# An attention pipeline with one iteration less between scores and transposes, another order of its units, and a quarter of its copies on VectorE

## The chip, the cores and the metric

One core of a Trainium2 chip. The metric is the device time of one execution in microseconds, from start to end of the program. Engines are named as TensorE (PE in the profile, and PEld for its weight loads), VectorE (DVE), ScalarE (ACT), GpSimd (POOL) and SyncE (SP), which only sends the weight transfers here.

## The reference

Two transformer-like blocks run one after the other over 512 tokens of width 1024. The second block holds, among much else, a sparse attention mixer with 16 heads of width 64 in 4 key groups. For each query it adds three attention results, each with a gate: over compressed keys, over selected blocks of 64 keys, and over a sliding window of 512 keys.

```python
n_sel = min(SLC_TOP_N, ns)                       # ns = 512 / 64 = 8, so all blocks are selected
p_slc = masked_softmax(einsum(qb, k_sel), smask)          # smask: key position <= query position
p_win = masked_softmax(einsum(qb, k_win), window_mask)    # window of 512: causal too
o = g_cmp * o_cmp + g_slc * (p_slc @ v_sel) + g_win * (p_win @ v_win)
y = o @ w_out
```

(abridged). At 512 tokens both of the last two are plain causal attention, with keys and values of their own. That is the work of the stage that is changed: 16 heads x 2 kinds x 4 query blocks of 128, where query block i sees 128(i+1) keys.

## The kernel before, in words

The program is a list of stages, each a block with one instruction queue per engine, written out by hand and tied together by semaphores. The stage in question is `nsa_attention` (line 3087 on). Its work is cut into N = 64 units `(u, j, i)`: u is one of 8 pairs of heads, j the kind (selected or window), i the query block. Each unit treats two heads, e = 0 and 1. Per unit:

- scores: TensorE, two matmuls of 128(i+1) columns into banks 2(it%2)+e (line 3136), and two of a causal mask (line 3139)
- the maximum over both, negated: VectorE (line 3214)
- exponential with row sums: ScalarE, one per head, into `p`, three buffers (line 3187, shown as xT in the profile)
- reciprocal, gate, and scaling of `p`: VectorE (lines 3221 to 3226)
- transposes of 128x128 blocks: TensorE, into bank 4 + e, one set only (line 3149)
- copies of the transposed blocks into `pT`, two buffers (shown as ln_gb): ScalarE (line 3181)
- products with the values, added up in bank 6 + u%2 over the 8 units of a pair of heads: TensorE (line 3165)

Once per 8 units TensorE also adds the compressed attention (line 3159), ScalarE copies the finished bank as a high part (line 3193) and VectorE forms the low part (line 3231). The output weights come in four slabs that are split in the same way: `S.hi` on ScalarE (line 201) and `S.lo` on VectorE (line 205), which waits for `S.hi`; two of the four are split inside the loop. After the loop TensorE multiplies by the output weights (line 394).

The loop is software pipelined. All engines run over an iteration count `it`, and each piece of work takes the unit `n = it - offset`. The order within an iteration is, before the change:

- TensorE: scores and mask of it, transposes of it-3, products of it-4
- ScalarE: copies of it-3, exponentials of it, high part of it-5, `S.hi` at it = 20 and 36
- VectorE: maximum of it, scaling of it-1, low part of it-6, `S.lo` at it = 22 and 38

Waits that matter: scores of it wait for the exponentials of it-2 (their bank); the transposes of n for the scaling of n and the copies of n-1; the products of n for the copies of n; the copies of n for the products of n-2.

Of the kernel before, what the change touches and what calls it, by code (L numbers as in the profile page):

```python
# [20 lines left out]
ACT = mybir.ActivationFunctionType  # L21
AX = mybir.AxisListType

P = 128
# [19 lines left out]
NH = 16  # L44
# [194 lines left out]
class Program:  # L239
# [2847 lines left out]
    def nsa_attention(self, m):  # L3087
# [4 lines left out]
        nc, ps, W = self.nc, self.ps, self.W  # L3092
        with self.new_stage() as ctx:
# [6 lines left out]
            st = sb(ctx, "na_st", [P, 4, 8])  # L3100
            causal = sb(ctx, "na_causal", [P, P])
            cb, ib = (sb(ctx, "na_" + n, [P, P], mybir.dt.bfloat16) for n in ("cb", "ib"))
            loaded, masked, s_done, maxed, exped, scaled, t_done, t_out, pv_done, hi_out, lo_out, \
                hi_done, lo_done, w_read, y_done, centred, own = self.sems(
                    "na", "loaded", "masked", "s_done", "maxed", "exped", "scaled", "t_done", "t_out",
                    "pv_done", "hi_out", "lo_out", "hi_done", "lo_done", "w_read", "y_done", "centred", "own")
            units = [(u, j, i) for u in range(NH // 2) for j in range(2) for i in (3, 2, 1, 0)]
            N, PAIR = len(units), 8
            S = Split(W, nc, ws, self.n_no, [2048] * 4, hi_done, lo_done, [(w_read, q + 1) for q in range(4)])
            self.n_ln += 1  # L3110
            block = ctx.enter_context(nc.Block())

            def banks_free(pe):
                def free(t):

                    if t == 0:
                        pe.wait_ge(exped, 2 * N)
                        pe.wait_ge(lo_out, KD - 1)
                    elif t == 2:
                        pe.wait_ge(t_out, 2 * N)  # L3120
                    elif t == 3:
                        pe.wait_ge(lo_out, KD)
                return free

            @block.tensor
            def _(pe):
                pe.wait_ge(masked, 2)
                for it in range(N + 4):
                    if it < N:
                        u, j, i = units[it]  # L3130
                        nk = P * (i + 1)
                        if it >= 2:
                            pe.wait_ge(exped, 2 * (it - 1))
                        for e in range(2):
                            r = slice(64 * e, 64 * e + 64)
                            nc.tensor.matmul(ps[:, 2 * (it % 2) + e, 0:nk], qT[r, u, P * i:P * (i + 1)],
                                             kd[r, j, u // 2, 0:nk], start=True, stop=False)
                        for e in range(2):
                            ins = nc.tensor.matmul(ps[:, 2 * (it % 2) + e, P * i:nk], ib[:], cb[:], start=False, stop=True)
                        ins.then_inc(s_done, 1)  # L3140
                    n = it - 3
                    if 0 <= n < N:
                        i = units[n][2]
                        for e in range(2):
                            pe.wait_ge(scaled, 2 * n + e + 1)
                            if n:
                                pe.wait_ge(t_out, 2 * n + e - 1)
                            for b in range(i + 1):
                                ins = nc.tensor.transpose(ps[:, 4 + e, P * b:P * (b + 1)], p[:, n % 3, e, P * b:P * (b + 1)],
                                                          self.ident[:])  # L3150
                            ins.then_inc(t_done, 1)
                    n = it - 4
                    if n >= 0:
                        u, j, i = units[n]
                        bank = 6 + u % 2
                        if n % PAIR == 0:
                            if u >= 2:
                                pe.wait_ge(lo_out, u - 1)
                            nc.tensor.matmul(ps[:, bank, :], vc[:, u // 2, P * (u % 2):P * (u % 2) + P], pcT[:, :, u // 2, :],
                                             start=True, stop=False)  # L3160
                        pe.wait_ge(t_out, 2 * n + 2)
                        c = 256 * j + 64 * (u // 2)
                        for b in range(i + 1):
                            for e in range(2):
                                ins = nc.tensor.matmul(ps[64 * e:64 * e + 64, bank, P * i:P * (i + 1)], vsw[:, b, c:c + 64],
                                                       pT[:, n % 2, e, P * b:P * (b + 1)], start=False, stop=(n % PAIR == PAIR - 1 and b == i))
                        ins.then_inc(pv_done, 1)
                self.tm_product3(pe, S, 0, 4, (oh, ol), w_read, y_done, banks_free(pe))

            @block.scalar  # L3170
            def _(act):
                act.dma_start(causal[:], self.const(2, "causal")).then_inc(loaded, 16)
                for it in range(N + 6):
                    n = it - 3
                    if 0 <= n < N:
                        nk = P * (units[n][2] + 1)
                        if n >= 2:
                            act.wait_ge(pv_done, n - 1)
                        for e in range(2):
                            act.wait_ge(t_done, 2 * n + e + 1)  # L3180
                            nc.scalar.copy(pT[:, n % 2, e, 0:nk], ps[:, 4 + e, 0:nk]).then_inc(t_out, 1)
                    if it < N:
                        i, s = units[it][2], it % 2
                        nk = P * (i + 1)
                        act.wait_ge(maxed, it + 1)
                        for e in range(2):
                            nc.scalar.activation(p[:, it % 3, e, 0:nk], ps[:, 2 * s + e, 0:nk], ACT.Exp, bias=st[:, it % 4, e:e + 1],
                                                 accum_out=st[:, it % 4, 2 + e:3 + e]).then_inc(exped, 1)
                    n = it - 5
                    if n >= 0 and n % PAIR == PAIR - 1:  # L3190
                        u = n // PAIR
                        act.wait_ge(pv_done, n + 1)
                        nc.scalar.copy(oh[:, u].bitcast(F32R), ps[:, 6 + u % 2, :]).then_inc(hi_out, 1)
                    if it in (20, 36):
                        S.hi(act, it // 16 - 1)
                S.hi(act, 2)
                S.hi(act, 3)
                act.preload_act_table_set("natural_log_exp_and_others")
                self.squares(act, qT[:, 0:2].rearrange("p a c -> p (a c)"), centred)

            @block.vector
            def _(dve):
# [3 lines left out]
                dve.wait_ge(loaded, 16)  # L3206
                V.tensor_copy(cb[:], causal[:]).then_inc(masked, 1)
                link(V.memset(self.lst[:], 0.0))
                for it in range(N + 7):
                    if it < N:  # L3210
                        i = units[it][2]
                        s, nk = it % 2, P * (i + 1)
                        dve.wait_ge(s_done, it + 1)
                        V.tensor_reduce(st[:, it % 4, 0:2], ps[:, 2 * s:2 * s + 2, 0:nk], AX.X, ALU.max, negate=True)\
                            .then_inc(maxed, 1)
                    n = it - 1
                    if 0 <= n < N:
                        u, j, i = units[n]
                        q, nk = st[:, n % 4], P * (i + 1)
                        dve.wait_ge(exped, 2 * n + 2)  # L3220
                        link(V.reciprocal(q[:, 4:6], q[:, 2:4]))
                        link(V.tensor_tensor(q[:, 6:8], q[:, 4:6],
                                             gates[:, i, 6 * u:6 * u + 6].rearrange("p (e c) -> p c e", c=3)[:, 1 + j], ALU.mult))
                        for e in range(2):
                            x = p[:, n % 3, e, 0:nk]
                            V.tensor_scalar(x, x, q[:, 6 + e:7 + e], None, ALU.mult).then_inc(scaled, 1)
                    n = it - 6
                    if n >= 0 and n % PAIR == PAIR - 1:
                        u = n // PAIR
                        dve.wait_ge(hi_out, u + 1)  # L3230
                        V.tensor_tensor(ol[:, u].bitcast(F32R), ps[:, 6 + u % 2, :], oh[:, u], ALU.subtract).then_inc(lo_out, 1)
                    if it in (22, 38):
                        S.lo(dve, it // 16 - 1)
                S.lo(dve, 2)
                S.lo(dve, 3)
# [50 lines left out]
```

## Time and profile before

| what | value |
|---|---|
| median of 3 runs | 2206.68 us (2201.05 to 2206.68) |
| profiled execution, its own time | 2206.68 us |
| its span, first to last instruction | 2204.8 us |
| mean granted TensorE clock, share of 2.4 GHz | 0.946 |
| TensorE busy over the span | 2011.4 us (91%) |
| the attention stage | 1689.4 to 1844.3 us |
| in it, busy: TensorE, VectorE, ScalarE | 153.0, 117.2, 123.8 us |

The span is the time between the first and the last instruction on the core's engines; the run's time has about 2 us around it. Busy time of TensorE is modelled for the ends of its matmuls, so neighbouring batches overlap in the profile, and the distance between their starts is what one costs in the queue.

### The profile page before, as it was taken

Reading aid. Unit: us, or ns where it says so; the run is one execution under the profiler, and the core shown is the slowest. Engines: PE = TensorE matmul, PEld = TensorE weight load, DVE = VectorE, ACT = ScalarE, POOL = GpSimd, SP = SyncE. Lnnn points to the kernel's source line nnn. Section 1 sums busy time; section 2 is a strip of 40 time slices with the busy share of each in tenths; the row PEclk is TensorE's granted clock in tenths of the full one; section 3 lists DMA queues with packets and bytes.
Section 4 is the critical chain, followed back from the end, with each engine's and each line's share of the span. In section 5 each row is a group of like instructions: output and inputs, shape, how many; then the busy total and the mean of one; then the engine's idle time right before and its main releaser. Section 6 shows DMA issues by size and latency. Waiting matters only on the chain. (4 is left out here: it accounts for less than half of the span.)

```text
span 2204.8 us, 29780 instructions
## 1 busy us (share of the span) xinstructions
PE 2011.4 (91%) x11992; PEld 1678.4 (76%) x11992; DVE 1354.0 (61%) x1896; ACT 957.8 (43%) x1403; POOL 156.0 (7%) x206
## 2 busy tenths in 40 slices
PE   5999997988999899899997999969997999799996
PEld 5888887877999788687676888847895667588884
DVE  7874454526555444632438999864405774799996
ACT  5653335321111000433437777732113884577773
POOL 3442000000000000000012000200000000100020
PEclk9999998998999999999997999979896999899998
DMA  7433111214222132231144999942240001299992
GB/s 216 113 70 105 58 58 63 93 49 97 96 96 77 60 112 78 83 96 58 43 139 160 406 382 386 386 126 63 77 139 22 21 21 53 80 382 389 388 387 121
DMA packets 161736, 322.39 MB, mean 146 GB/s; under 512 B 30096, under 2 KB 98384, under 8 KB 161600
## 3 DMA queue, kind: packets, MB, share of 16 engines
q1 hardware_dynamic: 133872, 282.92, 36.7%
q0 software_dynamic: 11488, 31.28, 4.4%
q10 hardware_dynamic: 16240, 6.29, 1.1%
q8 instruction: 96, 1.57, 0.3%
q14 instruction: 40, 0.33, 0.0%
HBM read 299.41 MB, written 17.89 MB: 144 GB/s over the span
## 5 line engine op out<-in xcount | busy, mean ns | idle before, releaser
L2289 PE MATMUL ps<-m_ws,m_xbT 128*128 128x512 f32 x1344 | 314.5, 390 | 0.0
L2289 PEld LDWEIGHTS ps<-m_ws,m_xbT 128*128 128x128 f32 x1344 | 251.8, 188 | 52.2
L2520 DVE TENSOR_TENSOR m_ws<-ring,m_ws 128x2048 fp32r<-128x2048 f32 x112 | 256.1, 2290 | 25.9 <-ACT m_ws L2369 15.0
L1630 PE MATMUL ps<-ffT,ff_ws 128*128 128x264 f32 (+1 forms) x1056 | 241.6, 324 | 4.4 <-DVE ff_ws L433 4.4
L2369 ACT CAST m_ws<-ring 128x2048 fp32r<-128x2048 f32 x112 | 213.0, 1906 | 35.2 <-PE ps L2331 30.3
L1630 PEld LDWEIGHTS ps<-ffT,ff_ws 128*128 128x128 f32 x1056 | 176.8, 190 | 20.2 <-DVE ff_ws L433 4.5
L1630 PE MATMUL ps<-ffT_lo,ff_ws 128*128 128x264 f32 (+1 forms) x528 | 170.3, 323 | 0.0
L2331 PE MATMUL ps<-m_ws,m_hT 128*128 128x512 f32 x672 | 168.8, 401 | 0.0
L2517 DVE TENSOR_TENSOR m_ws<-ring,m_ws 128x2048 fp32r<-128x2048 f32 x56 | 128.2, 2289 | 23.6 <-ACT m_ws L2367 23.4
L2331 PEld LDWEIGHTS ps<-m_ws,m_hT 128*128 128x128 f32 x672 | 123.3, 190 | 24.0
L2367 ACT CAST m_ws<-ring 128x2048 fp32r<-128x2048 f32 x56 | 107.0, 1910 | 49.4 <-PE ps L2289 35.3
L460 PE MATMUL ps<-fd_ws,fd_xs 128*128 128x512 f32 x528 | 121.9, 394 | 6.7 <-DVE fd_xs L433 6.7
L460 PEld LDWEIGHTS ps<-fd_ws,fd_xs 128*128 128x128 f32 x528 | 100.5, 191 | 28.1 <-DVE fd_xs L433 7.1
L1656 ACT COPY ff_a<-ps 128x528 f32<-128x528 f32 x22 | 13.3, 603 | 228.3 <-PE ps L1630 228.3
L1305 PE MATMUL ps<-hT,mx_ws 128*128 128x264 f32 x512 | 104.3, 296 | 8.4 <-PEq L265 5.4
L1630 PEld LDWEIGHTS ps<-ffT_lo,ff_ws 128*128 128x128 f32 x528 | 100.7, 191 | 8.2
L379 PE MATMUL ps<-nxh,np_ws 128*128 128x512 f32 x256 | 87.5, 416 | 5.9 <-DVE np_ws L205 5.9
L1305 PEld LDWEIGHTS ps<-hT,mx_ws 128*128 128x128 f32 x512 | 83.1, 195 | 9.1 <-DVE mx_ws L205 5.6
L205 DVE TENSOR_TENSOR mx_ws<-ring,mx_ws 128x2048 fp32r<-128x2048 f32 x25 | 57.2, 2291 | 50.2 <-ACT mx_ws L201 50.1
L205 DVE TENSOR_TENSOR gp_ws<-ring,gp_ws 128x2048 fp32r<-128x2048 f32 (+1 forms) x17 | 37.0, 2175 | 79.8 <-ACT gp_ws L201 79.7
L796 PE MATMUL ps<-hT,mx_ws 128*128 128x264 f32 x384 | 75.7, 293 | 4.2 <-ACT qkT L872 3.7
L429 DVE CAST ff_ws<-ring 128x2048 fp32r<-128x2048 f32 x22 | 26.9, 1224 | 84.8 <-PE ps L1630 76.0
(538 smaller groups left out, 4145.0 us busy)
## 6 DMA issues: line engine op xcount, KB each, us to landing
ring<-in_moe_w_gate SPq DMA_DIRECT2D x112, 512.0 KB, 5.4
ring<-in_moe_w_up SPq DMA_DIRECT2D x112, 512.0 KB, 7.3
ring<-in_moe_w_down SPq DMA_DIRECT2D x56, 1024.0 KB, 7.8
ring<-in_w_up SPq DMA_DIRECT2D x22, 1024.0 KB, 5.1
ring<-in_w_in SPq DMA_DIRECT2D x16, 1024.0 KB, 6.9
ring<-in_gla_w_in SPq DMA_DIRECT2D x12, 1024.0 KB, 5.2
ring<-in_w_down SPq DMA_DIRECT2D x11, 1024.0 KB, 5.1
ring<-in_nsa_w_in SPq DMA_DIRECT2D x10, 1024.0 KB, 7.9
```

Of the source, the lines that this page charges most:

```text
L205: self.nc.vector.tensor_tensor(self.part(q, 1), self.W.slot(self.slabs[q])[:, 0:self.sizes[q]], self.ws[:, q % self.slots, 0, 0:self.sizes ...
L379: ins = self.nc.tensor.matmul(out, w[a][:, k, col:col + m], x[b][:, k].bitcast(F32R), start=(k == 0 and a == b), stop=(k == n - 1 and a == 1))
L460: ins = self.nc.tensor.matmul(self.ps[:, 2 * t + hf, :], xs[:, i % 2, a, kk, P * t:P * (t + 1)].bitcast(F32R), w[b][:, kk, hf * 512:hf * 5 ...
L796: ins = nc.tensor.matmul(ps[:, b + hf, 0:HALF], w[wa][:, k, (i % 2) * P:(i % 2) * P + P], (hT, hlo)[xa][:, k, a:e].bitcast(F32R), start=(k ...
L1305: ins = nc.tensor.matmul(ps[:, 6 + hf, 0:HALF], wt[wa][:, k, (i % 2) * P:(i % 2) * P + P], (hT, hlo)[xa][:, k, a:e].bitcast(F32R), start=( ...
L1630: ins = nc.tensor.matmul(ps[:, bank, 0:b - a], w[j][:, k, s * P:(s + 1) * P], x[l][:, k, a:b], start=(k == 0 and j == l), stop=(k == KD - ...
L2289: ins = nc.tensor.matmul(ps[:, it % 2, :], xbT[:, blk % 2, a, 4 * half + k, :].bitcast(F32R), v[b][:, k, :], start=(half == 0 and k == 0 a ...
L2331: ins = nc.tensor.matmul(ps[:, 3 + 2 * (blk % 2) + hf, :], hT[:, u % 2, a, P * k:P * (k + 1)].bitcast(F32R), v[b][:, k, 512 * hf:512 * hf ...
L2367: nc.scalar.copy(part(q, 0), x).then_inc(hi_done, 1)
L2369: nc.scalar.copy(part(q, 0).rearrange("p (k j w) -> p j k w", k=4, j=2), x.rearrange("p (j k w) -> p j k w", k=4, j=2)).then_inc(hi_done, 1)
L2517: ins = V.tensor_tensor(part(q, 1), x, ws[:, q % SPLITS, 0], ALU.subtract)
L2520: ins = V.tensor_tensor(o, x.rearrange("p (j k w) -> p j k w", k=4, j=2), x0, ALU.subtract)
```

## The change

All of it is in `nsa_attention`.

- The units of a group of four come as i = 0, 3, 1, 2 instead of 3, 2, 1, 0.
- TensorE transposes unit it-2 (before: it-3) and multiplies unit it-3 (before: it-4).
- ScalarE runs the exponentials of it first, then the copies of it-2. The exponentials get a wait for the transposes of it-3, whose buffer they overwrite.
- For units with i = 2 or 3 the copy of the second head (e = 1) moves from ScalarE to VectorE, at the end of VectorE's iteration, after the scaling of it-1.
- The one semaphore for copies becomes three (even copies, odd by ScalarE, odd by VectorE). The transposes of n wait for all copies of n-1 before the first head, where before each head waited for its own.
- Low parts come one iteration earlier, and `S.lo` at it = 20 and 36 instead of 22 and 38; `S.hi` stays at 20 and 36.

```diff
@@ -3100,15 +3100,26 @@
             st = sb(ctx, "na_st", [P, 4, 8])
             causal = sb(ctx, "na_causal", [P, P])
             cb, ib = (sb(ctx, "na_" + n, [P, P], mybir.dt.bfloat16) for n in ("cb", "ib"))
-            loaded, masked, s_done, maxed, exped, scaled, t_done, t_out, pv_done, hi_out, lo_out, \
+            loaded, masked, s_done, maxed, exped, scaled, t_done, even_out, odd_out_act, odd_out_dve, pv_done, o_done, hi_out, lo_out, \
                 hi_done, lo_done, w_read, y_done, centred, own = self.sems(
-                    "na", "loaded", "masked", "s_done", "maxed", "exped", "scaled", "t_done", "t_out",
-                    "pv_done", "hi_out", "lo_out", "hi_done", "lo_done", "w_read", "y_done", "centred", "own")
-            units = [(u, j, i) for u in range(NH // 2) for j in range(2) for i in (3, 2, 1, 0)]
+                    "na", "loaded", "masked", "s_done", "maxed", "exped", "scaled", "t_done", "even_out", "odd_out_act", "odd_out_dve",
+                    "pv_done", "o_done", "hi_out", "lo_out", "hi_done", "lo_done", "w_read", "y_done", "centred", "own")
+            units = [(u, j, i) for u in range(NH // 2) for j in range(2) for i in (0, 3, 1, 2)]
             N, PAIR = len(units), 8
+
+            by_dve = [i >= 2 for u, j, i in units]
+            n_dve = [sum(by_dve[:n]) for n in range(N + 1)]
             S = Split(W, nc, ws, self.n_no, [2048] * 4, hi_done, lo_done, [(w_read, q + 1) for q in range(4)])
             self.n_ln += 1
             block = ctx.enter_context(nc.Block())
+
+            def transposes_out(eng, n):
+
+                eng.wait_ge(even_out, n)
+                if n - n_dve[n]:
+                    eng.wait_ge(odd_out_act, n - n_dve[n])
+                if n_dve[n]:
+                    eng.wait_ge(odd_out_dve, n_dve[n])
 
             def banks_free(pe):
                 def free(t):
@@ -3117,7 +3128,7 @@
                         pe.wait_ge(exped, 2 * N)
                         pe.wait_ge(lo_out, KD - 1)
                     elif t == 2:
-                        pe.wait_ge(t_out, 2 * N)
+                        transposes_out(pe, N)
                     elif t == 3:
                         pe.wait_ge(lo_out, KD)
                 return free
@@ -3125,7 +3136,7 @@
             @block.tensor
             def _(pe):
                 pe.wait_ge(masked, 2)
-                for it in range(N + 4):
+                for it in range(N + 3):
                     if it < N:
                         u, j, i = units[it]
                         nk = P * (i + 1)
@@ -3138,18 +3149,18 @@
                         for e in range(2):
                             ins = nc.tensor.matmul(ps[:, 2 * (it % 2) + e, P * i:nk], ib[:], cb[:], start=False, stop=True)
                         ins.then_inc(s_done, 1)
-                    n = it - 3
+                    n = it - 2
                     if 0 <= n < N:
                         i = units[n][2]
+                        if n:
+                            transposes_out(pe, n)
                         for e in range(2):
                             pe.wait_ge(scaled, 2 * n + e + 1)
-                            if n:
-                                pe.wait_ge(t_out, 2 * n + e - 1)
                             for b in range(i + 1):
                                 ins = nc.tensor.transpose(ps[:, 4 + e, P * b:P * (b + 1)], p[:, n % 3, e, P * b:P * (b + 1)],
                                                           self.ident[:])
                             ins.then_inc(t_done, 1)
-                    n = it - 4
+                    n = it - 3
                     if n >= 0:
                         u, j, i = units[n]
                         bank = 6 + u % 2
@@ -3158,7 +3169,7 @@
                                 pe.wait_ge(lo_out, u - 1)
                             nc.tensor.matmul(ps[:, bank, :], vc[:, u // 2, P * (u % 2):P * (u % 2) + P], pcT[:, :, u // 2, :],
                                              start=True, stop=False)
-                        pe.wait_ge(t_out, 2 * n + 2)
+                        transposes_out(pe, n + 1)
                         c = 256 * j + 64 * (u // 2)
                         for b in range(i + 1):
                             for e in range(2):
@@ -3170,23 +3181,25 @@
             @block.scalar
             def _(act):
                 act.dma_start(causal[:], self.const(2, "causal")).then_inc(loaded, 16)
-                for it in range(N + 6):
-                    n = it - 3
+                for it in range(N + 5):
+                    if it < N:
+                        i, s = units[it][2], it % 2
+                        nk = P * (i + 1)
+                        act.wait_ge(maxed, it + 1)
+                        if it >= 3:
+                            act.wait_ge(t_done, 2 * (it - 2))
+                        for e in range(2):
+                            nc.scalar.activation(p[:, it % 3, e, 0:nk], ps[:, 2 * s + e, 0:nk], ACT.Exp, bias=st[:, it % 4, e:e + 1],
+                                                 accum_out=st[:, it % 4, 2 + e:3 + e]).then_inc(exped, 1)
+                    n = it - 2
                     if 0 <= n < N:
                         nk = P * (units[n][2] + 1)
                         if n >= 2:
                             act.wait_ge(pv_done, n - 1)
-                        for e in range(2):
+                        for e in range(1 if by_dve[n] else 2):
                             act.wait_ge(t_done, 2 * n + e + 1)
-                            nc.scalar.copy(pT[:, n % 2, e, 0:nk], ps[:, 4 + e, 0:nk]).then_inc(t_out, 1)
-                    if it < N:
-                        i, s = units[it][2], it % 2
-                        nk = P * (i + 1)
-                        act.wait_ge(maxed, it + 1)
-                        for e in range(2):
-                            nc.scalar.activation(p[:, it % 3, e, 0:nk], ps[:, 2 * s + e, 0:nk], ACT.Exp, bias=st[:, it % 4, e:e + 1],
-                                                 accum_out=st[:, it % 4, 2 + e:3 + e]).then_inc(exped, 1)
-                    n = it - 5
+                            nc.scalar.copy(pT[:, n % 2, e, 0:nk], ps[:, 4 + e, 0:nk]).then_inc(odd_out_act if e else even_out, 1)
+                    n = it - 4
                     if n >= 0 and n % PAIR == PAIR - 1:
                         u = n // PAIR
                         act.wait_ge(pv_done, n + 1)
@@ -3206,7 +3219,7 @@
                 dve.wait_ge(loaded, 16)
                 V.tensor_copy(cb[:], causal[:]).then_inc(masked, 1)
                 link(V.memset(self.lst[:], 0.0))
-                for it in range(N + 7):
+                for it in range(N + 6):
                     if it < N:
                         i = units[it][2]
                         s, nk = it % 2, P * (i + 1)
@@ -3224,12 +3237,19 @@
                         for e in range(2):
                             x = p[:, n % 3, e, 0:nk]
                             V.tensor_scalar(x, x, q[:, 6 + e:7 + e], None, ALU.mult).then_inc(scaled, 1)
-                    n = it - 6
+                    n = it - 2
+                    if 0 <= n < N and by_dve[n]:
+                        nk = P * (units[n][2] + 1)
+                        if n >= 2:
+                            dve.wait_ge(pv_done, n - 1)
+                        dve.wait_ge(t_done, 2 * n + 2)
+                        V.tensor_copy(pT[:, n % 2, 1, 0:nk], ps[:, 5, 0:nk]).then_inc(odd_out_dve, 1)
+                    n = it - 5
                     if n >= 0 and n % PAIR == PAIR - 1:
                         u = n // PAIR
                         dve.wait_ge(hi_out, u + 1)
                         V.tensor_tensor(ol[:, u].bitcast(F32R), ps[:, 6 + u % 2, :], oh[:, u], ALU.subtract).then_inc(lo_out, 1)
-                    if it in (22, 38):
+                    if it in (20, 36):
                         S.lo(dve, it // 16 - 1)
                 S.lo(dve, 2)
                 S.lo(dve, 3)
```

## Rows read from the trace of the kernel before

**Rows 1.** Stretches, the stage: length, PE, PEld, DVE, ACT, POOL busy, clock, DMA, GB/s.

```profile
1689.40:1844.30 154.90, 152.98 (x1360) 95.55 (x1360) 117.22 (x330) 123.78 (x393) 0.00 (x0) 0.97 0.05 15
```

**Rows 2.** Timeline of TensorE, one group (start, duration, instructions merged).

```profile
1764.73 1.13 PE L3136 MATMUL ps<-nkd,nqT 64*128 64x512 f32 x4
1765.79 0.28 PE L3139 MATMUL ps<-na_cb,na_ib 128*128 128x128 bf16 x2
...
1766.66 1.09 PE L3165 MATMUL ps<-ln_gb,nvsw 128*64 128x128 f32 x16
1767.69 0.92 PE L3136 MATMUL ps<-nkd,nqT 64*128 64x384 f32 x4
1768.54 0.28 PE L3139 MATMUL ps<-na_cb,na_ib 128*128 128x128 bf16 x2
1768.66 0.61 PE L3149 MATMUL ps<-ident,xT 128*128 128x128 f32 x4
1769.20 0.88 PE L3165 MATMUL ps<-ln_gb,nvsw 128*64 128x128 f32 x12
1770.00 0.70 PE L3136 MATMUL ps<-nkd,nqT 64*128 64x256 f32 x4
...
1770.76 0.39 PE L3149 MATMUL ps<-ident,xT 128*128 128x128 f32 x2
1771.08 0.66 PE L3165 MATMUL ps<-ln_gb,nvsw 128*64 128x128 f32 x8
...
1773.55 1.13 PE L3136 MATMUL ps<-nkd,nqT 64*128 64x512 f32 x4
```

**Rows 3.** Waits from 1700 to 1840 us (total us, times, longest us).

```profile
PE ps L3136 <- ACT xT L3187: 0.7, 4, 0.2
```

**Rows 4.** Timeline of TensorE, score starts of units 4 and 60.

```profile
1698.92 1.13 PE L3136 MATMUL ps<-nkd,nqT 64*128 64x512 f32 x4
...
1829.67 1.13 PE L3136 MATMUL ps<-nkd,nqT 64*128 64x512 f32 x4
```

**Rows 5.** Timeline of VectorE, in brackets the idle time before.

```profile
1768.86 0.96 DVE L3214 TENSOR_REDUCE na_st<-ps 128x2 f32<-128x768 f32 x1 [0.74 <-PE ps L3139]
...
1771.57 0.16 DVE L3221 RECIPROCAL na_st<-na_st 128x2 f32<-128x2 f32 x1
...
1772.62 0.42 DVE L3214 TENSOR_REDUCE na_st<-ps 128x2 f32<-128x256 f32 x1
```

**Rows 6.** Groups by shape, the stage (busy us, mean ns | idle before).

```profile
L3187 ACT ACTIVATE xT<-ps,na_st 128x512 f32<-128x512 f32 x32 | 21.7, 684 | 8.1 <-DVE na_st L3214 7.9
L3214 DVE TENSOR_REDUCE na_st<-ps 128x2 f32<-128x1024 f32 x16 | 19.6, 1224 | 12.7 <-PE ps L3139 12.7
L3187 ACT ACTIVATE xT<-ps,na_st 128x384 f32<-128x384 f32 x32 | 18.5, 586 | 0.8
L3181 ACT COPY ln_gb<-ps 128x512 f32<-128x512 f32 x32 | 17.3, 590 | 1.6 <-PE ps L3149 1.6
L3181 ACT COPY ln_gb<-ps 128x384 f32<-128x384 f32 x32 | 13.8, 485 | 7.2 <-PE ps L3149 7.2
L205 DVE TENSOR_TENSOR na_ws<-ring,na_ws 128x2048 fp32r<-128x2048 f32 x2 | 4.6, 2285 | 0.0
L201 ACT CAST na_ws<-ring 128x2048 fp32r<-128x2048 f32 x2 | 3.8, 1916 | 0.0
```

**Rows 7.** Groups by shape, VectorE over the whole span.

```profile
L2656 DVE COPY ln_gb<-ps 128x1024 f32<-128x1024 f32 x10 | 12.2, 1218 | 0.0
```

**Rows 8.** Timeline of the stage's last units, ScalarE and TensorE.

```profile
1840.60 0.89 ACT L3181 COPY ln_gb<-ps 128x384 f32<-128x384 f32 x2
...
1841.65 0.66 PE L3149 MATMUL ps<-ident,xT 128*128 128x128 f32 x4
```

**Rows 9.** Timeline of TensorE in an earlier stage.

```profile
288.43 0.36 PE L1305 MATMUL ps<-hT,mx_ws 128*128 128x264 f32 x1 [1.93 <-ACT gT L1341]
```

**Rows 10.** Table of stretches, the same place, columns as in rows 1.

```profile
288.00:292.00 4.00, 3.57 (x16) 3.35 (x17) 0.29 (x1) 0.55 (x3) 0.00 (x0) 0.64 0.00 0
```

## Prediction

> **What bounds the kernel now.** The change touches one stage, so I read that stage first. The table of stretches [rows 1] shows what the stage is: it lasts 154.9 us of the span, TensorE is busy for 153.0 of them, ScalarE for 123.8, VectorE for 117.2. A busy TensorE can hide waits, so the second view is the timeline of TensorE alone for one group of four units [rows 2]. The reader is to see that every batch starts where the one before it stops issuing: scores, mask, transposes, products, scores again, and 8.82 us from one 512-column score to the next (1764.73 to 1773.55). The third view, the waits [rows 3], agrees: for the score matmuls TensorE waited 0.7 us for an exponential in 140 us. So TensorE's own issue is the bound, and the queues of ScalarE and VectorE have slack behind it. The group that starts at 1698.92 and the one at 1829.67 [rows 4] are 14 groups apart: 130.75 us, against 14 x 8.82 = 123.5. The 7.3 us above are what comes on top of the four units: seven compressed products of line 3159 (at most 7.3 / 7 = 1.04 us each) and two weight slabs. That is all a better overlap can win in the middle of the stage, and TensorE does the same matmuls afterwards.
>
> The Trainium skill says otherwise (Perfetto Trace Analysis, section Identifying the Most-Contended Engine): headroom of TensorE is to be read from the busy share of its weight loads. By that rule the 95.6 us of weight loads in 154.9 leave room for a large gain. The starts in [rows 2] leave none that this change reaches, and the sum goes by them.
>
> **The change, part by part.** Notation: unit k is the one whose scores TensorE issues in iteration k. Units of a group come as i = 0, 3, 1, 2 instead of 3, 2, 1, 0, so odd k are the wide ones (k = 1 has i = 3 and 512 columns, k = 3 has i = 2 and 384).
>
> *Work.* No matmul, exponential or maximum is added. 32 copies (odd half, i = 3 and 2, 16 each of 128x512 and 128x384) go from ScalarE to VectorE. ScalarE is relieved of 16 x (0.590 + 0.485) = 17.2 us [rows 6]. VectorE has no such copy here; the nearest is 128x1024 out of the same memory in 1.218 us [rows 7], so 128x512 is about 0.61 to 0.69 (half of it, and half plus a fixed part); I take 0.69 and 0.55. Bounds: 0.48, if the copy ran as fast as the narrower ScalarE one, and 0.75 for a slower form; neither matters as long as VectorE is not the last to arrive, which is worked out below. VectorE gets 16 x 1.24 = 20 us, and has 154.9 - 117.2 = 37.7 us free.
>
> *Waits.* Transposes move one iteration nearer (it-3 to it-2), products too (it-4 to it-3), and on ScalarE the exponential of k now stands ahead of the copy of k-2. The transposes of unit k-1, issued in iteration k+1, need the copies of unit k-2 (their bank). That copy stands on ScalarE behind the exponential of k, which needs the maximum of k, which needs the scores of k. Before the change the copy that the transposes needed stood behind the exponential of k-1 and the chain had a whole iteration more. So the new chain runs from the mask of k through maximum, exponential and copy to transposes k-1, then products k-2 and the scores of k+2, and it closes every two iterations.
>
> Its length for odd k, each step from a row. Mask start to maximum start: 1768.54 to 1768.86, 0.32 [rows 2, 5]. Maximum: 1.23 or 0.96 [rows 5, 6]. To the exponential: taken as 0.03. Two exponentials: 2 x 0.684 = 1.37 or 2 x 0.586 = 1.17 [rows 6]; starts are a trifle closer than durations, so I take 1.34 and 1.14. One copy: 0.485 (k = 1 copies i = 2) or 0.590 (k = 3 copies i = 3). Copy to transposes: 1840.60 + 0.89 = 1841.49 to 1841.65, 0.16 [rows 8]. That is 3.57 for k = 1 and 3.20 for k = 3, up to the first transpose. Then TensorE's slots [rows 2]. After k = 1: transposes i = 0, 0.32 (1770.76 to 1771.08); products i = 2, 0.80 (1769.20 to 1770.00); scores of 384, 0.85 (1767.69 to 1768.54): 1.97. After k = 3: transposes i = 1, 0.54; products i = 3, 1.03; scores of 512, 1.06: 2.63. Sum over a group: 3.57 + 1.97 + 3.20 + 2.63 = 11.37 us, where TensorE's own issue needs 8.82. TensorE has two stalls per group, 2.55 together, about 1.4 after k = 1 and 1.2 after k = 3. With 0.05 us more at the restart I take 11.42. For even k the maxima and exponentials are of 128 and 256 columns and there is no stall.
>
> *VectorE beside it.* Its odd copy stands behind the scaling of unit k-1. For k = 3: 0.32 + 0.96 (maximum) + at most 1.05 (reciprocal to the end of scaling, 1771.57 to 1772.62, for a wider unit [rows 5]) + 0.69 + 0.16 = 3.18 against 3.20 on ScalarE. So VectorE is hidden behind ScalarE's copy, by little; without that cover each 0.1 us more of the copy costs 0.1 x 16 = 1.6 us.
>
> *The slabs.* The low-part split (2.285 us on VectorE [rows 6]) moves from iterations 22 and 38 to 20 and 36; the high-part cast on ScalarE (1.916 us) stays at 20 and 36. VectorE's iteration 20 therefore ends in a wait for a cast that stands behind an exponential and two copies of the same iteration. Queued behind it on VectorE is the maximum of unit 21 (512 columns, an odd k), and behind that the chain. Counting from the mask of k = 1: the mask of k = 3 comes at 3.57 + 1.97 = 5.5, ScalarE's copy after it ends at 5.5 + 3.0 = 8.6; the exponentials and two copies of k = 4 are narrower than those of the rows (2 x 0.586 + 2 x 0.485 = 2.1; I take 1.9), so 10.5; the cast ends at 12.4, the split at 14.7; the maximum could have started at 11.37 + 0.32 = 11.7. That is 3.0 us twice, 6.1 us. Bounds: nothing, if the cast were early, and 2 x 4.2.
>
> *What the stalls absorb.* The product of line 3159 comes after the transposes of a k = 3 iteration, inside the stall of 1.2 us; at 1.04 at most it fits. So the 7.3 us above the floor go away.
>
> *Head and tail.* The first unit is narrow, which is cheap, but the chain holds from k = 1 on: one stall of k = 1 and k = 3 falls ahead of unit 4, partly hidden since no transposes stand in the queue yet. I take 0.7 of their 2.6 us. At the tail, from the score start of unit 60 to the end: before 1844.3 - 1829.67 = 14.6 [rows 1, 4]; after, 4.4 to the mask of 61, 5.5 to that of 63, then 3.2 of chain and 3.9 of the last transposes and products: 17.0, so 2.4 more. Together 3.
>
> *Clock.* The whole stage runs at 2.4 GHz but for its first microseconds (0.97 [rows 1]). An earlier stage shows the price of idleness: after 1.93 us without a matmul the granted clock fell to 0.64 in the next four microseconds [rows 9, 10]. The two slab stalls are 3.0 + 1.4 = 4.4 us, so I expect a fall there, about 1 us each: 2.
>
> **The sum.** Middle: 14 x 11.42 + 6.1 = 166.0, against 130.75: +35.2. Head and tail +3, clock +2: +40.2 us. The profiled execution took 2206.68 us (span 2204.8), the same as the median of the three, so the forecast is 2247 us.
>
> **Rivals.**
>
> *Not slower.* TensorE stays the bound: the copy of k-2 is never late. It decides if the chain of 11.37 shrinks below 8.82, by 2.5 us a group, as it would if VectorE's share and the earlier exponential freed ScalarE by more than the queue order costs. For it: ScalarE's 17 us relief. Against it: the order of ScalarE's queue is in the code, and each step has its row. The time: 1 us of slab waits and some 2 of drain saved, 2204; a gain over 0.3% (6.6 us) would need nearly all of the 7.3 us.
>
> *Half the stalls.* One of the two odd units is covered, as a step overlaps more than its row shows: +20, 2227.
>
> *The clock drops for good.* The stalls of 1.2 to 1.4 us, two in 11.4, could put TensorE at 1.2 GHz for much of the stage. For it: the fall after 1.93 us. Against it: my ordinary stalls are shorter, and TensorE works some 78% of the time. Price: TensorE's slots in the chain, 1.97 + 2.63 = 4.6, double; if half of the stage is at the low level, 2.3 x 14 = 32 more: 2279. The Trainium skill (TensorE: Matmul & The Clock Gate, section HAM oscillation) describes a kernel that falls back in every one of its waits; by that rule this rival is the case of the slab stalls at least.
>
> **How the numbers follow.** Chances: forecast 0.73, its own range 2236 to 2256 (slab term 0 to 8, steps 0.1 us off in a chain run 14 times); clock 0.09; half the stalls 0.05; not slower 0.13. The range 2224 to 2262 leaves out the not-slower case, the clock case at its full price and some of the rest. A measurement of this kernel tells about 0.3% from no change: slower by more 0.86, within 0.11, faster 0.03.
>
> **What the profile will show.** Right: about 11.4 us between score starts of 512 columns; TensorE waiting before the transposes (line of the transposes) for a ScalarE copy, some 30 times, 1.0 to 1.4 us each; the maximum no longer the longest waiter; two waits of VectorE for the slab cast with 4 us of idle TensorE behind each; VectorE copies near 0.69 and 0.55. Wrong: a period near 8.8; transposes released by VectorE's copy; a granted clock well below 0.95 in the stage. What would make it wrong: a step of the chain that is not there, above all the copy's place behind the exponential.

## The result, and the profile after

The changed kernel takes 2241.62 us (median of 4 runs, 2237.32 to 2246.29) against 2203.86 us (4 runs). The ratio is 1.0173, with a 95% interval of 1.0142 to 1.0203: slower by 1.7%. The forecast was 2247 us, 40.2 us above the 2206.68 us that it started from. Measured are 37.8 us above a median that a fourth run has lowered to 2203.86; so 2247 is 5.4 us too high, 2.4 by its sum and 2.8 by its starting point.

The difference lies in the attention stage. From its first score to the first matmul with the output weights it took 154.88 us before (1689.44 to 1844.32) and takes 192.68 us now (1686.74 to 1879.42): 37.8 us more. The table of stretches of the changed kernel (columns as in [rows 1]) shows the whole stage and its middle:

```profile
1686.70:1879.40 192.70, 162.43 (x1360) 98.71 (x1360) 135.19 (x362) 106.49 (x361) 0.00 (x0) 0.95 0.04 12
1699.50:1865.70 166.20, 139.43 (x1192) 85.30 (x1190) 118.76 (x318) 94.15 (x319) 0.00 (x0) 0.97 0.04 14
```

TensorE has the same 1360 matmuls, but 30 us in which it does nothing; VectorE has 18 us more work and ScalarE 17 us less, as the 32 copies have moved. No engine is busy for the whole stage, so the limit should be a chain of waits that runs across engines. The waits of the changed kernel from 1700 to 1866 us (total us, times, longest us; the transposes are line 3160, ScalarE's copies 3201, the exponentials 3192, the maximum 3227):

```profile
ACT xT L3192 <- DVE na_st L3227: 70.6, 29, 3.8
DVE na_st L3227 <- PE ps L3150: 40.3, 33, 3.0
...
PE ps L3160 <- ACT ln_gb L3201: 26.5, 21, 3.9
```

Where [rows 3] had 0.7 us of waits for TensorE, there are now 26.5 before the transposes, in 21 stalls, all on a ScalarE copy. The three lines are one loop: the maximum waits for the mask, the exponential for the maximum, the transposes for the copy. The timeline shows one turn of it, k = 1 of a group (the unit with 512 columns), from the mask on (start, duration, in brackets the idle time before):

```profile
1711.77 0.28 PE L3150 MATMUL ps<-na_cb,na_ib 128*128 128x128 bf16 x2
...
1712.10 1.23 DVE L3227 TENSOR_REDUCE na_st<-ps 128x2 f32<-128x1024 f32 x1 [1.89 <-PE ps L3150]
...
1713.36 0.69 ACT L3192 ACTIVATE xT<-ps,na_st 128x512 f32<-128x512 f32 x1 [2.83 <-DVE na_st L3227]
...
1714.04 0.68 ACT L3192 ACTIVATE xT<-ps,na_st 128x512 f32<-128x512 f32 x1
...
1714.70 0.47 ACT L3201 COPY ln_gb<-ps 128x384 f32<-128x384 f32 x1
...
1715.22 0.44 PE L3160 MATMUL ps<-ident,xT 128*128 128x128 f32 x2 [1.07 <-ACT ln_gb L3201]
```

It takes 0.33 us to the start of the maximum, 1.26 to the first exponential, 1.34 for the two exponentials, 0.47 for the copy and 0.05 to the transposes, 3.45 us in all. The turn for k = 3 goes from 1706.02 to 1709.10, 3.08 us. The input of the transposes had been ready since its scaling ended (1714.10); they waited only for the bank that the copy reads. The group, 8.82 us in [rows 2], takes 11.22 (1699.49 to 1710.71).

The two weight slabs stand out. Two of the fifteen distances between 512-column scores are 15.82 and 15.59 us instead of 11.22. In the first of them, the mask at 1745.44 is that of the 512-column unit, and the maximum at 1748.61 is the one that waits for it:

```profile
1744.44 1.93 ACT L201 CAST na_ws<-ring 128x2048 fp32r<-128x2048 f32 x1
1745.44 0.28 PE L3150 MATMUL ps<-na_cb,na_ib 128*128 128x128 bf16 x2
...
1746.40 2.29 DVE L205 TENSOR_TENSOR na_ws<-ring,na_ws 128x2048 fp32r<-128x2048 f32 x1 [1.55 <-ACT na_ws L201]
...
1748.61 1.22 DVE L3227 TENSOR_REDUCE na_st<-ps 128x2 f32<-128x1024 f32 x1
...
1751.73 0.69 PE L3160 MATMUL ps<-ident,xT 128*128 128x128 f32 x2 [3.90 <-ACT ln_gb L3201]
...
1753.83 1.65 PE L3147 MATMUL ps<-nkd,nqT 64*128 64x384 f32 x4
```

The low-part split waits 1.55 us for the cast and runs 2.29 us. The maximum behind it starts 3.17 us after its mask, 2.8 more than the usual 0.33, and TensorE idles 3.90 us where it idles 1.07 elsewhere. The score of 384 columns after the stall takes 1.65 us in place of 0.92 in [rows 2], and the granted clock is 0.50 of 2.4 GHz, that is 1.2 GHz. The table of stretches there:

```profile
1750.00:1752.00 2.00, 0.27 (x2) 0.28 (x2) 1.89 (x8) 1.97 (x6) 0.00 (x0) 0.55 0.92 350
1752.00:1754.00 2.00, 2.00 (x16) 1.34 (x17) 0.86 (x2) 1.05 (x6) 0.00 (x0) 0.50 0.36 141
```

So a slab costs 2.8 us of lateness, and the rest of its longer distance, 1.8 and 1.5 us, comes with the slow clock: 9.0 us for both slabs.

### The profile page after: what moved, and what is told of

The parts are those of the page before. It is cut to its first block and busy times, and to the rows that moved or that the text cites. A ratio compares the mean times of both kernels' runs of the same rounds, so it can differ in the third digit from the quotient of the medians.

```text
span 2240.5 us, 29936 instructions
## 1 busy us (share of the span) xinstructions
PE 2018.3 (90%) x11992; PEld 1680.6 (75%) x11992; DVE 1373.8 (61%) x1928; ACT 940.0 (42%) x1371; POOL 156.1 (7%) x206
## 5 line engine op out<-in xcount | busy, mean ns | idle before, releaser
L1305 PE MATMUL ps<-hT,mx_ws 128*128 128x264 f32 x512 | 103.8, 295 | 8.4 <-PEq L265 5.4
L1656 ACT COPY ff_a<-ps 128x528 f32<-128x528 f32 x22 | 13.2, 601 | 228.3 <-PE ps L1630 228.3
L3192 ACT ACTIVATE xT<-ps,na_st 128x128 f32<-128x128 f32 (+3 forms) x128 | 66.3, 523 | 86.2 <-DVE na_st L3227 84.7
L3227 DVE TENSOR_REDUCE na_st<-ps 128x2 f32<-128x256 f32 (+1 forms) x64 | 52.6, 821 | 47.0 <-PE ps L3150 46.9
```

The lines of the kernel that those rows point to most:

```text
L1305: ins = nc.tensor.matmul(ps[:, 6 + hf, 0:HALF], wt[wa][:, k, (i % 2) * P:(i % 2) * P + P], (hT, hlo)[xa][:, k, a:e].bitcast(F32R), start=( ...
```

## The experiments

Each kernel was timed in three rounds beside the kernel before, whose median was 2201.62 to 2203.99 us in these rounds; the changed kernel stood in a round of its own (2203.86 for the kernel before), so that 2 us between kernels of different rounds tell nothing. "Period" is the usual distance between 512-column scores of one profiled run, and where the compressed product of line 3159 shows, the distance with it stands behind a stroke (before: 8.82 / 9.69); "stage" is its length as above (before: 154.9, changed: 192.7). The cuts of code are abridged: `...` stands for lines left out, and the words behind it or behind `#` are added. In the names, b_ is an edit on the kernel before, a_ one on the changed kernel, c_ and d_ are mixtures.

| kernel | median us | ratio, 95% interval | period | stage |
|---|---|---|---|---|
| b_expfirst | 2231.95 | 1.0130 (1.0113 to 1.0148) | 10.50 / 11.27 | 183.6 |
| b_distance2 | 2211.23 | 1.0045 (1.0028 to 1.0062) | 9.65 / 10.08 | 165.1 |
| b_slabearly | 2213.06 | 1.0038 (1.0025 to 1.0052) | 8.83 / 9.69 | 164.4 |
| b_unitorder | 2206.94 | 1.0011 (0.9999 to 1.0024) | 8.82 / 9.69 | 157.3 |
| d_orderdve | 2219.48 | 1.0068 (1.0052 to 1.0085) | 9.53 / 10.2 | 169.9 |
| a_copiesfirst | 2234.27 | 1.0144 (1.0127 to 1.0162) | 10.75 | 185.4 |
| a_slabback | 2238.78 | 1.0162 (1.0145 to 1.0179) | 11.22 | 187.4 |
| a_distance3 | 2251.94 | 1.0236 (1.0218 to 1.0254) | 11.28 / 12.14 | 205.9 |
| a_allact | 2262.33 | 1.0279 (1.0262 to 1.0296) | 12.12 | 210.5 |
| a_unitsback | 2246.25 | 1.0198 (1.0181 to 1.0215) | 11.02 / 11.87 | 200.1 |
| c_mixed | 2211.82 | 1.0043 (1.0026 to 1.0059) | 9.03 / 9.80 | 163.7 |

### One edit alone, on the kernel before

**b_expfirst**, the exponentials ahead of the copies.

```diff
 for it in range(N + 6):
+    if it < N:
+        act.wait_ge(maxed, it + 1)
+        if it >= 3:
+            act.wait_ge(t_done, 2 * (it - 2))
+        ...   exponentials of it
     n = it - 3
     if 0 <= n < N:
         ...   copies of n
-    if it < N:
-        ...   exponentials of it
```

> The kernel before with one edit: on ScalarE the exponentials of unit k stand ahead of the copies of k-3 (with the wait for the transposes of k-3 that this needs). Distances, order of units and engines of the copies stay. Theory A (the queue order makes the chain mask, maximum, exponential, copy, next transposes; the distance does not enter it): the period of a group goes from 8.8 to about 10.7 us, the run to about 2204 + 15 x 1.9 = 2232. Theory B (the distance of two iterations is what costs): no change within 0.3%, about 2204.

2231.95, 30 us more than the kernel before in the same rounds: as theory A had it, and theory B falls. But the waits show that half of the loop is another one than expected (transposes are line 3149 here, exponentials 3181, copies 3190):

```profile
ACT xT L3181 <- PE ps L3149: 21.2, 21, 2.3
...
PE ps L3149 <- ACT ln_gb L3190: 9.9, 24, 1.4
```

The exponential of k overwrites the buffer of unit k-3, whose transposes at this distance are of the same iteration. Standing ahead of the copies, the exponentials wait for them 21 times. For the unit with 128 columns, say, the transposes start at 1717.20 and the exponential at 1718.37, after 1.14 us of waiting. The forecast of 10.7 us for the period (10.50 measured) was right with a chain that left this wait out, and that is in part luck.

**b_distance2**, the shorter distances alone.

```diff
-    n = it - 3      # transposes (TensorE), copies (ScalarE)
+    n = it - 2
-    n = it - 4      # products
+    n = it - 3
+    if it >= 3:     # ahead of the exponentials
+        act.wait_ge(t_done, 2 * (it - 2))
```

> The kernel before with the other edit alone: transposes of k-2 and products of k-3 in iteration k, ScalarE's copies of k-2 still ahead of the exponentials of k. Theory A: the copies are in time, only the scaling of the wide unit is 0.3 us late once a group, so a period of about 9.1 and some us for the slabs, about 2209. Theory B: 30 us or more, about 2235 to 2240.

The added wait is met already when it is reached, since ScalarE's copies ahead of it need the same transposes. 2211.23: near theory A, and at least 24 us short of theory B. The cost is in front of the transposes again, but released by VectorE's scaling ("PEld ps L3149 <- DVE xT L3228: 10.1, 22, 1.5" in its waits). It comes at two places of a group and not at one as expected: from mask to transposes it takes 0.46 us (1703.76 to 1704.22) and 0.50 us (1725.32 to 1725.82), where it takes 0.12 without a wait in [rows 2]. The second place is there only in groups without a compressed product. So the period is 9.65 and not 9.1.

**b_slabearly**, only the low-part splits at 20 and 36.

```diff
-    if it in (22, 38):
+    if it in (20, 36):
         S.lo(dve, it // 16 - 1)
```

> The kernel before with the low-part splits at iterations 20 and 36 alone. Theory A: VectorE waits in iteration 20 for the cast that stands behind ScalarE's exponentials, the next maximum comes 4.6 us late and, with the slack of some 1 us that the before order has, TensorE stalls 3 to 3.6 us: twice that is 6 to 7 us, about 2208. Rival: the slack covers it, 2202.

2213.06, 9 us above the kernel before in the same rounds (2203.99), where theory A had 6 to 7. The timeline and the stretches (columns as above) show the parts of the first slab:

```profile
1740.50 2.29 DVE L205 TENSOR_TENSOR na_ws<-ring,na_ws 128x2048 fp32r<-128x2048 f32 x1 [3.00 <-ACT na_ws L201]
...
1744.98 0.80 PE L3136 MATMUL ps<-nkd,nqT 64*128 64x128 f32 x4 [2.93 <-ACT xT L3187]
```

```profile
1745.00:1752.00 7.00, 7.00 (x34) 4.44 (x36) 4.40 (x13) 3.60 (x14) 0.00 (x0) 0.54 0.25 98
```

TensorE idles 2.93 us, about what was expected, and then works 7 us at a granted clock of 0.54. From the end of the stall to the next score of 384 columns it takes 7.82 us (1744.98 to 1752.80) for batches that take 4.85 without a stall: 3.0 us. The second slab has the same stall of 2.93 us, and the same batches take 6.44 us (1788.05 to 1794.49): 1.6 us. The expectation left the clock out, and this is the rest of the loss.

**b_unitorder**, only `for i in (0, 3, 1, 2)`.

> The kernel before with the units of a group in the order i = 0, 3, 1, 2 alone. Theory A: TensorE is the bound in either order, 8.8 a group, no change within 0.3%, 2200 to 2204. Rival (the order by itself makes a wide unit late): 2208 or more.

2206.94 lies between the two theories' figures, but the kernel before had 2203.99 in the same rounds, and the ratio's interval reaches 1: no change that can be told, as theory A says. The period is the same to 0.01 us. The profiled stage is 2.4 us longer, 1.5 of them in the four groups around the slabs.

**d_orderdve**, order of the units and odd copies on VectorE, with the distances, ScalarE's order and the slabs as before.

> Of the change only the order of the units, the odd copies on VectorE and their semaphores; distances, copies ahead of the exponentials and slabs at 22 and 38 as before. Theory A: ScalarE's copies are in time; VectorE's odd copy for i = 2 stands behind the scaling of an i = 3 unit and, with 0.26 us to TensorE, comes 2.9 us after the mask where TensorE covers 2.4, so 0.5 us a group, a period of 9.3 and about 2210. Rival (it relieves ScalarE, which waits behind nothing then): no slower than before, 2202.

2219.48, 15.5 us above the kernel before in the same rounds: theory A in direction, twice its size. The period is 9.53 and not 9.3, and the compressed product and the slabs add to it. The transposes wait for VectorE's copy:

```profile
1713.54 0.55 DVE L3246 COPY ln_gb<-ps 128x384 f32<-128x384 f32 x1
...
1714.35 0.41 PE L3160 MATMUL ps<-ident,xT 128*128 128x128 f32 x2 [0.33 <-DVE ln_gb L3246]
```

As the order alone costs nothing that can be told, what slows this kernel is VectorE's copies behind the scaling, while ScalarE's copies are in time. The new semaphores came with them and were not tried by themselves.

### One edit undone, on the changed kernel

**a_copiesfirst**, ScalarE's copies of k-2 ahead of the exponentials of k again.

```diff
+    n = it - 2
+    ...   copies of n
     if it < N:
         ...   exponentials of it
-    n = it - 2
-    ...   copies of n
```

> The changed kernel with ScalarE's order back: copies of k-2 ahead of the exponentials of k. Theory A: ScalarE is no longer last; now VectorE's odd copy, which stands behind the scaling of k-1, is: 2.87 and 2.89 us from the mask against 2.21 and 2.01 that TensorE covers, so stalls of 0.7 and 0.9 us released by VectorE, a period near 10.4, 14 us less than the changed kernel, about 2228. Theory B: no change from 2242. If VectorE's copies cost nothing, 2204 plus the slabs' 9.

2234.27, 7 us below the changed kernel (the profiled stage is 7.3 us shorter) where 14 were expected. The releaser changes as theory A says:

```profile
PE ps L3160 <- DVE ln_gb L3246: 18.1, 18, 3.6
```

Both turns are 3.06 us from the mask (1705.76 to 1708.82, 1710.81 to 1713.87), not 2.87 and 2.89. The difference is the last step: VectorE's copies end at 1708.56 and 1713.61, and TensorE starts 0.26 us later, where it starts 0.05 after ScalarE's in the changed kernel.

**a_slabback**, the splits at 22 and 38.

> The changed kernel with the low-part splits of the slabs back at iterations 22 and 38. The two groups with a slab took 4.6 and 4.4 us more than the others in the changed kernel, with the clock at 1.2 GHz for part of it. Theory A: the split then delays a maximum by about 1.2 us instead of 2.8 and the clock stays up, so 6 to 7 us less, about 2235. Rival: VectorE loses the 2.3 us wherever the split stands, no change.

2238.78, with an interval that overlaps that of the change. The profile tells more: the stage is 5.3 us shorter (187.4), and where the slabs made two groups of 15.82 and 15.59 us there is one of 12.12 at the first slab and two of 12.33 and 12.28 at the second. The rival falls by this one profile; the times alone can't decide it. The clock did not stay up altogether: both slabs leave a stall of 1.80 us, and after the second one the granted clock was 0.56 and 0.58 for 4 us (1806 to 1810).

**a_distance3**, the distances of before.

> The changed kernel with the distances of before (transposes of k-3, products and copies one later), all else as changed: exponentials first, odd copies on VectorE, new order of units, early slabs. Theory A (queue order): the copy that the transposes of k-2 need still stands behind the exponential of k, so the chain is as long as before the edit: 3.5 + 2.2 and 2.9 + 2.4, a period of about 11.1, a run within 5 us of the changed kernel's 2242. Theory B (distance): back to 8.8 a group, about 2210.

2251.94: theory B falls once more, and theory A's size is missed, as the kernel gets 10 us slower (the stage 13.2). The chain itself is nearly as long as theory A says (11.1): 11.28 us without a compressed product, 11.22 in the change. Of the 13.2 us, 6.4 are the seven groups with a product. The product comes one iteration later now, behind the second stall (transposes at 1723.94 after 0.92 us idle, product at 1724.84). In the change it comes ahead of the second stall (product at 1740.69, transposes at 1742.77). So it is hidden no longer, and the group takes 12.14. Some 5 us are head and tail of the longer pipeline, and 1.4 the two slabs.

The exponentials wait for transposes here as in b_expfirst ("ACT xT L3192 <- PE ps L3160: 27.3, 22, 2.1" in the waits). It is the largest number that the edit brings, and it costs next to nothing: the groups that have this wait and no product are 0.06 us longer than those of the change.

**a_allact**, no copy on VectorE.

```diff
-    by_dve = [i >= 2 for u, j, i in units]
+    by_dve = [False for u, j, i in units]
```

> The changed kernel with all copies on ScalarE. Theory A: the chain holds two copies in place of one for the wide units, 0.39 and 0.48 us more, so a period of 11.2 + 0.87 = 12.1 and a run of 2242 + 13 = 2255. Rival (VectorE's copies cost more than they relieve): 2242 or less.

The period is 12.12, as worked out, with a compressed product or without. The run is 7 us above the expectation. Three groups without a slab take 12.85, 13.32 and 13.23 us, and in each of them the clock falls. The first of them:

```profile
1730.90 0.41 PE L3160 MATMUL ps<-ident,xT 128*128 128x128 f32 x2 [1.49 <-ACT ln_gb L3201]
...
1732.04 1.53 PE L3147 MATMUL ps<-nkd,nqT 64*128 64x384 f32 x4
```

The score takes 1.53 us in place of 0.92, and the granted clock is 0.55 and 0.59 in the four microseconds from 1732. The same stands at 1772 to 1776 (0.79, 0.50) and 1850 to 1854 (0.92, 0.50), each time after the stall of 1.49 us. That is 3 us of the 7. Inside the change, then, VectorE's copies save 20 us, 13 of them by the period: they take one copy out of the chain. It is in the chain only because the transposes wait for both copies before the first head; that new rule by itself was not tried.

**a_unitsback**, the old order of units.

> The changed kernel with the units of a group in the old order i = 3, 2, 1, 0. Theory A: the worse of the two chains (iterations with i = 3 and i = 1) sums to 10.6 to 10.8, half a microsecond less than the 11.2 of the new order, where both wide units fall into one chain: about 8 us less, 2234. Rival (the new order evens out the load and so helps): more than 2242.

2246.25, so the expectation of 2234 is wrong. The ratios' intervals of this kernel and of the change overlap, but the profiled stage is 7.4 us longer, which speaks for the rival. The group without a compressed product is shorter, as expected, but by 0.2 us (11.02) and not by half a microsecond; the last to release is now in part VectorE's copy (6.6 us of waits, 9 times), at 0.26 us to TensorE. The group with a product takes 11.87, as the product falls outside the stalls, and the two slab groups take 17.73 and 17.08 us, 3.4 more than in the change.

### What is left with three parts undone

**c_mixed**: copies first, all on ScalarE, slabs back; distance and unit order as changed.

> The changed kernel with copies ahead of the exponentials, all copies on ScalarE and the slabs back at 22 and 38; what is left of the change is the distance of two and the order of the units. Theory A: no copy is late; what remains is the scaling of the narrow units, about 0.1 us late at two places of a group now that VectorE to TensorE has shown 0.26 us from end to start; period 8.8 to 9.1, the drain 1 to 2 us shorter, so 2200 to 2208, no different from before or just so. If distance two is costly by itself in any order, 2211 as with the distance alone.

2211.82: 30 us of the 38 are gone, and the run is where b_distance2 is (2211.23). So the time is the one expected for a distance that costs the same in any order. But it is not the same loss. The period is 9.03 / 9.80, as theory A had it, where the distance in the old order has 9.65 / 10.08; that is 6 us less over 14 groups. What eats most of it are the slabs: each leaves a stall of 1.88 us before the transposes, with a granted clock down to 0.54 and 0.50 behind it, and each pair of groups is 3.5 us longer than usual, where the pairs of b_distance2 are 1.5 longer.

No kernel here beats the one before.

## Why the prediction came out as it did

**TensorE's issue as the bound, no gain to be had.** Nothing here speaks against it: of the change and eleven other kernels none is faster, and the period of 8.82 comes back where the other engines keep up (b_unitorder, b_slabearly). Weight loads were busy for only 62% of the stage before, and none of these orders found room in that.

**The chain.** Right in place: the transposes are released by ScalarE's copy, twice a group. Its length of 11.42 was 0.20 too long, 2.8 us over 14 groups. Each turn came out 0.12 shorter than worked out (3.45 for 3.57, 3.08 for 3.20), nearly all of it the step from copy to transposes: taken as 0.16, measured at 0.05. The 0.16 was misread from [rows 8]. The copy does end there 0.16 us ahead of the transposes, but what released them was VectorE's scaling, as the row of their weight loads in the kernel before says:

```profile
1841.65 0.42 PEld L3149 LDWEIGHTS ps<-ident,xT 128*128 128x128 f32 x4 [0.17 <-DVE xT L3226]
```

TensorE's slots after the restart came out 0.06 and 0.04 longer (2.03 and 2.67), where the prediction added 0.05 for both.

That the exponential ahead of the copy makes this chain is shown by b_expfirst from one side. From the other side a_copiesfirst gives only 7 us back, because VectorE's copy arrives almost as late: its turns are 3.06 and 3.06 us. With the exponentials, VectorE's copies and the slabs all put back (c_mixed), 30 us come back.

**VectorE just behind ScalarE.** Right for the change: the copies take 0.684 and 0.552 us (taken: 0.69 and 0.55), and no transposes waited for them between 1700 and 1866 us. The margin for k = 3 was as thin as forecast, partly by luck. VectorE's copy ends at 1708.82; with the 0.26 us to TensorE that other kernels show, it would have released the transposes at 1709.08, and ScalarE's did at 1709.10. The step was taken as 0.16, 0.10 too short, and VectorE's work before it as 0.22 too long (3.02 for 2.80).

**The distances.** The prediction counted no term for them beside the chain. With the old order of units and of ScalarE's queue they cost 10 us of stage, through the scaling (b_distance2). With the exponentials first they save 13, because the compressed product meets a stall and the pipeline is shorter by an iteration (a_distance3). Neither size was worked out ahead.

**The slabs.** The place was right, and so nearly was the lateness: 6.1 us were forecast, 5.7 measured. The clock was taken too cheap: 2 forecast, 3.3 measured.

**The absorbed product.** Right for all but two groups (11.22 with and without it; 11.33 and 11.25). It fills the stall of k = 3 in every second group, which is why TensorE waits 21 times and not the "some 30" of the prediction. The stalls are 1.07 and 0.90 us, where about 1.4 and 1.2 were forecast.

**Head and tail.** Forecast were 3 us. To the first score of unit 4 it takes 10.64 us (1686.74 to 1697.38) against 9.48, and from that of unit 60 on 16.07 (1863.35 to 1879.42) against 14.65: 2.6 us.

**The sum.** The middle took 165.97 us (1697.38 to 1863.35) against a forecast of 166.0 and 2 for the clock. The chain was 2.8 too dear, the slabs with the clock 0.9 too cheap: the agreement of 37.8 with 40.2 is in part luck.

**The rivals.** *Not slower* is excluded. *Half the stalls*: both stalls are there. *The clock drops for good*: no. Stalls of about 1 us left it at 1.00, and only the two slab stalls of 3.90 us brought it down. The rival was nearer than this sounds, since stalls of 1.49 us were enough in three groups of a_allact. The Trainium skill (TensorE: Matmul & The Clock Gate, section HAM oscillation) describes a kernel in which each wait lets the clock fall. The traces agree for the waits of 2.93 and 3.90 us, and show none of it for those of 1.07.

## What to carry to other kernels

In a pipeline written out by hand, take each wait of the bounding engine and ask which instruction its releaser stands behind in its own queue, and what that one waits for; the distance in iterations says little until this is known. Sum the loop that results and hold it against the engine's own issue time per turn. A large total in the waits does not show that a wait is in the loop: 27.3 us of ScalarE's in a_distance3 cost 0.06 us a group. Where two engines arrive nearly together, undoing one order shows only the difference between them, so undo both. And read the slab groups and the product apart from the period, as the same total can hide two different losses (b_distance2 and c_mixed).

## What was not expected of the hardware

TensorE started 0.05 us after the end of a ScalarE copy (1715.17 to 1715.22; 0.10 where it waited for the second of two) and 0.26 us after that of a VectorE copy, in three kernels (a_copiesfirst, d_orderdve, a_unitsback); why is not known.

What a stall does to the clock did not follow from its length alone. Of the equal stalls of 2.93 us in b_slabearly, the first was followed by 7 us at a granted clock of 0.54, which cost 3.0 us, as much as the stall, and the second by a loss of 1.6 us. Of the two of 1.80 us in a_slabback only one brought the clock down. In a_allact the stall of 1.49 us comes back in nearly every group, and the clock fell in three of those without a slab.
